# Moving both mixing stages ahead of both feed-forward stages, with a seven-product output projection

## What was changed

The order becomes: input and output projection of pair 0, the same of pair 1, and then the feed-forward of each pair. The output projection runs two of its eight units plainly and six in seven products over both tiles. Its result is scaled by the gain and stored to DRAM (mod); the residual is made later from mod and x, two chunks at a time: that of pair 0 beside the input projection of pair 1 (MIX_AT), that of pair 1 beside the first pair's gate and up products (CHAIN_AT). The squares of pair 1's x are made beside the input projection of pair 0 (NX_AT), and the operands of the next stage beside the output projection (SIDE). All column blocks of gate and up are in seven products for pair 0, and all but one (STD_F) for pair 1.

```diff
-STD_P = 3
+STD_F = 14
...
-GROUPS = [(kind, f) for f in range(STD_P, 22) for kind in ("g", "u")]
-NG = len(GROUPS)
-NEXT_AT = {n + 14 * t + 1: (t, 2 * n) for t in range(2) for n in range(8)}
+GROUPS = [[(f, kind) for f in order for kind in ("g", "u")]
+          for order in (list(range(22)), list(range(STD_F + 1, 20)) + list(range(STD_F)) + [20, 21])]
+NG = [len(order) for order in GROUPS]
+N_PLAIN = 2
+OUT_PLAIN = [(par, i) for par in range(2) for i in range(2 * N_PLAIN)]
+OUT_SEQ = list(OUT_PLAIN)
+for _u in range(N_PLAIN, 9):
+    if _u > N_PLAIN:
+        OUT_SEQ += [(1, 2 * _u - 1), (0, 2 * _u - 1)]
+    if _u < 8:
+        OUT_SEQ += [(0, 2 * _u), (1, 2 * _u)]
+OUT_POS = {par_i: n for n, par_i in enumerate(OUT_SEQ)}
+N_MO = 10
+SIDE = {n: list(range(5 * n - 10, 5 * n - 5)) for n in range(2, 6)}
+SIDE[6], SIDE[7] = list(range(20, 26)), list(range(26, 32))
+NX_AT = {2 + n: n for n in range(KC)}
+MIX_AT = {1 + n: n for n in range(KC)}
+CHAIN_AT = {2 + n: n for n in range(KC)}
...
+            def out_stat(p, u):
+                for par in range(2):
+                    b = bank("ost", p, par, keep=True) if u == 0 else ps("ost", p, par)
+                    q.wait_ge(dv.sem, dv.at("out_add", p, par, u))
+                    ones_mm(b[:], out_sq(u, par)[:, 0:TT], u == 0, u == 7).then_inc(mm.sem, mm.tick(("ost", p, par, u)))
+                    if u == 7:
+                        bank_ring.give("ost", p, par)
+
+            def out_p4(p, u):
+                q.wait_ge(dv.sem, dv.at("oc22", p, u))
+                product(ps("oa", p, u), quad(("out", p, u), 3), held8(OT4), False, ("oP4", p, u), ("unit", "out", p, u))
...
+                for u in range(N_PLAIN, 8):
+                    st, z = ("out", p, u), u % 2
+                    a = bank("oa", p, u)
+                    unit_ready(st)
+                    product(a, quad(st, 0), xgk(32), True, ("oP1", p, u))
+                    b = bank("ob", p, u)
+                    q.wait_ge(dv.sem, dv.at("oS1", p, u))
+                    q.wait_ge(dv.sem, dv.at("oT", p))
+                    product(b, SQ(z, 0), held8(OT1), True, ("oP5", p, u))
+                    if u > N_PLAIN:
+                        out_p4(p, u - 1)
+                    q.wait_ge(ac.sem, ac.at("os1", p, u))
+                    q.wait_ge(dv.sem, dv.at("oS2", p, u))
+                    product(a, SQ(z, 1), held8(OT2), False, ("oP6", p, u))
+                    if u == N_PLAIN:
+                        out_stat(p, 0)
+                    c = bank("oc", p, u)
+                    product(c, quad(st, 1), xgk(40), True, ("oP2", p, u))
+                    q.wait_ge(ac.sem, ac.at("os5", p, u))
+                    q.wait_ge(dv.sem, dv.at("oS4", p, u))
+                    product(b, quad(st, 0), lambda k: F0[:, k, :], False, ("oP3", p, u))
+                    q.wait_ge(ac.sem, ac.at("oh2", p, u))
+                    q.wait_ge(dv.sem, dv.at("oS3", p, u))
+                    product(a, quad(st, 2), held8(OT3), False, ("oP7", p, u))
+                    out_stat(p, u - 1)
...
+                    if p == 0 and n == 0:
+                        out_stat(1, 7)
+                    if p == 0 and n - 3 in CHAIN_AT:
+                        chain_stat(1, CHAIN_AT[n - 3])
...
             first_norm(0)
             for p in range(2):
                 in_stage(p)
-                out_tile(p, 0)
-                out_tile(p, 1)
-                std_tile(p, 0)
-                std_tile(p, 1)
+                out_stage(p)
+            for p in range(2):
+                if p == 1:
+                    std_tile(p, 0)
+                    std_tile(p, 1)
                 gu_fast(p)
...
+            def mixed_evac(p, par, i, src, *released):
+
+                u, e = divmod(i, 2)
+                if u >= 2:
+                    q.wait_ge(mm.sem, mm.at("ost", p, par, u - 2))
+                elif u == 1:
+                    q.wait_ge(mm.sem, mm.at("pst", p, 15, 1))
+                else:
+                    q.wait_ge(dv.sem, dv.at("y", p, 15))
+                act(AF.Square, out_sq(u, par)[:, e * TT:(e + 1) * TT], src, ("out_sq", p, par, i))
+                out = mo_take(p, par, i)
+                q.activation(out=out, in_=src, func=AF.Identity, scale=cst(C_G1 + i)).then_inc(
+                    ac.sem, ac.tick(("mo", p, par, i), *released))
...
+            def chain_x1(p, n):
+                par, m = divmod(n, 8)
+                km, kx = 2 * n % 4, (2 * n + 1) % 4
+                mo, x = chain_buf(p, km), chain_buf(p, kx)
                 q.wait_ge(ac.sem, ac.at("rs1", p, par))
-                q.wait_ge(ac.sem, ac.at("e", "out", p, par, 0))
-                chain_scale(p, par, 0)
-
-            def chain_x1(p, par, i):
-                if i + 1 < KC:
-                    q.wait_ge(ac.sem, ac.at("e", "out", p, par, i + 1))
-                    chain_scale(p, par, i + 1)
-                q.wait_ge(x_in[par][i // 2].sem, x_in[par][i // 2].at("x", 2 * p + par, i // 2, "r"))
-                q.wait_ge(dv.sem, dv.at("ms", p, par, i))
-                tt(xs(i, par), mov(i), xs(i, par), ALU.add, ("x1", p, par, i))
-
-            def chain_xf(p, par, i):
-                q.wait_ge(ac.sem, ac.at("rs2", p, par))
-                if par == 1:
-                    q.wait_ge(x1_out[1][i // 4].sem, x1_out[1][i // 4].at("x1", p, 1, i // 4))
-                q.wait_ge(dv.sem, dv.at("x1", p, par, i))
-                if par == 1 and i >= 1:
-                    q.wait_ge(dv.sem, dv.at("xf", p, 1, i // 2))
-                stt(xg(par, i), xs(i, par), cst(C_G2 + i), Tt[1][:], ALU.mult, ("xf", p, par, i))
-
-            def out_tile(p, par):
-                for i in range(KC):
-                    if par == 0 and i == 0:
-                        window_sums(p, 15)
-                        heads(p, 15)
-                        pools(p, 14)
-                    if par == 0 and i == 5:
-                        pools(p, 15)
-                    if par == 1 and i == 0:
-                        chain_start(p, 0)
-                    if par == 1 and 1 <= i < 9:
-                        chain_x1(p, 0, 2 * i - 2)
-                        chain_x1(p, 0, 2 * i - 1)
-                    if par == 1 and 11 <= i < 15:
-                        for x in range(4 * (i - 11), 4 * (i - 10)):
-                            chain_xf(p, 0, x)
-                    if i >= 1:
-                        acc_add("out", p, par, i - 1)
-                acc_add("out", p, par, KC - 1)
+                q.wait_ge(chain_in[km].sem, chain_in[km].at("cm", p, n))
+                tt(two(mo), two(mo), rs1v(p, par).unsqueeze(1).to_broadcast([128, 2, TT]), ALU.mult, ("ms", p, n))
+                q.wait_ge(chain_in[kx].sem, chain_in[kx].at("cx", p, n))
+                q.wait_ge(dv.sem, dv.at("ms", p, n))
+                tt(x, mo, x, ALU.add, ("x1", p, par, m))
...
+            def chain_add(p, n):
+                q.wait_ge(ac.sem, ac.at("chain_sq", p, n))
+                sq = chain_sq(p, n)
+                tt(sq[:, 0:TT], sq[:, 0:TT], sq[:, TT:2 * TT], ALU.add, ("chain_add", p, n))
...
+            def side(p, x):
+
+                (t, k), i = divmod(x, KC), x % 6
+                q.wait_ge(side_in[i].sem, side_in[i].at("side", p, x))
+                if p == 0:
+                    q.wait_ge(ac.sem, ac.at("x_rs2", t))
+                    q.wait_ge(mm.sem, mm.at("in_done", 0, 1))
+                    stt(xg(t, k), side_buf(x), cst(C_G0 + k), Tt[2 + t][:], ALU.mult, ("side", p, x), ("xg", 1, t, k))
+                else:
+                    q.wait_ge(ac.sem, ac.at("rs2", 0, t))
+                    q.wait_ge(mm.sem, mm.at("in_done", 1, 1))
+                    stt(xg(t, k), side_buf(x), cst(C_G2 + k), rs2v(0, t), ALU.mult, ("side", p, x), ("xf", 0, t, k))
...
+            for n in range(KC):
+                load_square(n)
+            out_stage(0)
+            chain(0)
+            out_stage(1)
+            chain(1)
```

More of the change, by code:

```diff
@@ L182 @@
 HALF = TT // 2
[L185 to L191, removed]
+HALVES = [(STD_F, e2) for e2 in range(2)]
 def unit_stages():
@@ L280, in build_program @@
         chunk_in = {i: count(f"chunk_in{i}") for i in range(8)}
-        next_in = [count(f"next_in{i}") for i in range(4)]
+        mo_out = [count(f"mo_out{i}") for i in range(N_MO)]
+        chain_in = [count(f"chain_in{i}") for i in range(4)]
+        square_in = [count(f"square_in{i}") for i in range(2)]
+        side_in = [count(f"side_in{i}") for i in range(6)]
         rs_io = [count(f"rs_io{i}") for i in range(2)]
@@ L307, in gt, with ot @@
             return Tt[gt_ring.of.get(key, 0)]
+        def ot(*key):
+            return Tt[ot_ring.of.get(key, 0)]
         def cst(c):
@@ L583, in stats @@
                         pool_mm(p, x)
+                    beside(p, s)
                 def plain(s, col):
@@ new lines, in block @@
+                        done = [("out", p, par, i)]
+                        if par == 1 and i % 2 == 1:
+                            done.append(("unit", *st))
```

(153 more changed lines are left out.)

761 lines of the change are left out of this document (399 added, 362 removed).

## The program it belongs to

```python
h = rms_norm(x, ln_mix_pre)
proj = einsum("bsd,de->bse", h, w_in)                 # 2048 -> 4096: B, C, u, v
y_conv = head_norm(B * conv3_causal(C * u))
y_pool = head_norm(group_linear(trailing_mean(v) - v)) * pool_scale
mix_out = concat(y_conv, y_pool) @ w_out              # 2048 -> 2048
x = x + rms_norm(mix_out, ln_mix_post)
hf = rms_norm(x, ln_ffn_pre)
ff = (silu(hf @ w_gate) * (hf @ w_up)) @ w_down       # 2048 -> 5632 -> 2048
x = x + rms_norm(ff, ln_ffn_post)
```

## The kernel as it stood

| | us |
|---|---|
| time, median of 3 runs (2422.7 to 2423.66) | 2423.42 |
| the profiled execution | 2422.85 |
| its span, slowest core | 2421.3 |
| spans of the 8 cores | 2418.2 to 2421.3 |
| TensorE busy | 2363.6 |
| VectorE busy | 1294.7 |
| ScalarE busy | 679.3 |

### One profiled run, no edit

The page is one execution under the profiler, slowest core; times in us unless marked ns, Lnnn a source line. Parts: engine busy times, 40 slices in busy tenths (PEclk is TensorE's granted clock), DMA queues, the critical chain, the costliest instruction groups (busy, mean ns, idle before and its releaser), DMA issues.

```text
span 2421.3 us, 31725 instructions; the slowest of 8 cores (2418.2 to 2421.3 us)
## 1 busy us (share of the span) xinstructions
PE 2363.6 (98%) x11371; PEld 1083.3 (45%) x11371; DVE 1294.7 (53%) x1922; ACT 679.3 (28%) x1250; POOL 147.4 (6%) x254
## 2 busy tenths in 40 slices
PE   6999999999999999999999999999999999999996
PEld 2444444444444444444444444444444444444445
DVE  5666547465455547333667772655545454552236
ACT  2233444133333221111223334432222222201133
POOL 0000000000000000000110000000000000000002
PEclk9999999999999999999999999999999999999998
DMA  9898668679898544867598736847444444456656
GB/s 213 136 133 114 225 216 186 114 136 151 135 145 143 101 85 92 169 142 230 153 167 138 122 100 230 216 115 132 87 87 88 87 87 87 79 109 138 190 198 140
DMA packets 74939, 339.92 MB, mean 140 GB/s; under 512 B 7968, under 2 KB 14368, under 8 KB 52256
## 3 DMA queue, kind: packets, MB, share of 16 engines
q0 software_dynamic: 35680, 240.14, 55.0%
q1 hardware_dynamic: 39104, 97.75, 12.5%
HBM read 466.31 MB, written 65.54 MB: 220 GB/s over the span
## 4 chain that ended last, share of the span: by engine, by line
PE 93%; DVE 4%; issue 2%; DMA 1%; ACT 1%; DVEq 0%; SPq 0%; ACTq 0%; POOLq 0%
PE bank L74 93%; DVE XG L80 1%; DVE F L80 1%; DVE unit L80 1%; DVE XG L86 1%; DMA unit<-wst_in 1%; DMA F<-xt 0%; ACT tt L77 0%; ACT F L77 0%; DVE F L86 0%; SPq L92 0%; DVE tt L80 0%; ACT L77 0%; DVEq L71 0%; DVE bank L80 0%
## 5 line engine op out<-in xcount | busy, mean ns | idle before, releaser
L74 PE MATMUL bank<-XG,unit 128*128 128x512 bf16 x8032 | 1767.0, 380 | 15.8 <-DVE XG L80 6.4
L74 PEld LDWEIGHTS bank<-XG,unit 128*128 128x128 bf16 x8032 | 785.1, 98 | 969.9 <-issue 32.2
L77 ACT ACTIVATE tt<-bank 128x512 f32<-128x512 f32 (+2 forms) x594 | 353.4, 597 | 1099.4 <-PE bank L74 944.8
L74 PE MATMUL bank<-F,unit 128*128 128x512 bf16 (+1 forms) x2640 | 559.2, 369 | 1.7 <-ACT F L77 1.3
L74 PEld LDWEIGHTS bank<-F,unit 128*128 128x128 bf16 x2640 | 258.0, 98 | 287.1 <-issue 4.0
L80 DVE TENSOR_TENSOR unit<-unit 128x1024 bf16<-128x1024 bf16 (+1 forms) x480 | 303.6, 669 | 54.0 <-PE bank L74 38.0
L80 DVE TENSOR_TENSOR bank<-bank,tt 128x512 f32<-128x512 f32 x152 | 106.4, 700 | 340.7 <-PE bank L74 340.7
L80 DVE TENSOR_TENSOR tt<-bank,tt 128x512 f32<-128x512 f32 x134 | 92.5, 691 | 190.8 <-PE bank L74 190.8
L80 DVE TENSOR_TENSOR F<-bank,tt 128x512 bf16<-128x512 f32 (+1 forms) x144 | 99.4, 691 | 116.5 <-PE bank L74 97.8
L77 ACT ACTIVATE tt<-F 128x512 bf16<-128x512 f32 (+2 forms) x155 | 92.3, 607 | 234.3 <-DVE F L80 194.7
L80 DVE TENSOR_TENSOR tt<-tt 128x512 f32<-128x512 f32 (+1 forms) x142 | 97.9, 690 | 103.5 <-ACT tt L77 97.7
(11 more groups left out here) (57 smaller groups left out, 575.3 us busy)
## 6 DMA issues: line engine op xcount, KB each, us to landing
unit<-wst_gu POOLq DMA_DIRECT2D x92, 1024.0 KB, 10.0
unit<-wst_in POOLq DMA_DIRECT2D x32, 1024.0 KB, 16.9
unit<-wo_bf POOLq DMA_DIRECT2D x32, 1024.0 KB, 9.2
unit<-wst_dp POOLq DMA_DIRECT2D x32, 896.0 KB, 10.6
unit<-wq_bf POOLq DMA_DIRECT2D x16, 1024.0 KB, 12.8
F<-xt SPq DMA_DIRECT2D x55, 256.0 KB, 6.4
F<-xt SPq DMA_DIRECT2D x27, 512.0 KB, 10.9
yT<-XG SPq DMA_DIRECT2D x22, 512.0 KB, 4.2
```

Of the source, the lines that this page charges most:

```text
L74: return self.engine.matmul(out, **kw) if self.engine is not None else Nothing()
L77: return self.engine.activation(**kw) if self.engine is not None else Nothing()
```

## Forecast, written ahead of the run

TensorE was taken to bound the kernel nearly everywhere, so time follows the count of 512-column matmuls: 2423.4 - 35.8 for 166 fewer + 6 for stalls = about 2394 us, range 2385 to 2411.

## Measured

Run time went up by 4.8%.

The changed kernel takes 2545.25 us (median), against 2423.54 us for the kernel before in the same comparison: a ratio of 1.048, 95% interval 1.043 to 1.054. It is slower by 4.8%. Medians given for the changed kernel and the experiments may count disturbed executions, ratios leave them out.

The account below looks back on a forecast made before the run.

Parts of the forecast that it names:

- The count of matmuls: Whole kernel: 96 fewer in output projection, 48 and 32 in gate and up, about 10 added; net 166 fewer, 35.8 us less.
- the allowance for stalls: Gate and up and input stages: 6 us allowed for stalls from added spills and reloads, with DMA the tighter resource.
- the DMA share would pass 1: First gate and up stage: share 0.87 already; some 25 MB of chain traffic replaces about 5 MB of x in about 200 us.
- the ring of prefetched weight units: First gate and up stage: prefetched units should absorb most of the DMA share passing 1.
- VectorE "still fits": Second input stage: VectorE's 140.73 of 205 us becomes about 180; it still fits, but waits get closer.
- its DMA share of 1.05 and 8.4 MB more: First input stage: DMA share is 1.05 in one stretch and 8.4 MB are added; covered by the 6 us for stalls.
- its saving: Output projection: 512 to 464 matmuls per pair, six of eight units at 56 instead of 64, 96 fewer in all.
- The way to slower: 32 chain steps: in-order VectorE waits for late loads, holding products 1.5 us or more each; 2435 us, slower 0.08.

## Review

### Why the prediction was wrong

It said 2394 us, and 0.87 for faster. The kernel took 2545. Below, the excess of a stage is its time less 0.2155 us for each of its 512-column matmuls, that is idle time of TensorE and time at the lower clock, as a median of the eight cores.

**The count of matmuls: right.** The forecast was 166 matmuls fewer at 0.2155 us, 35.8 us. The profile shows exactly 166 fewer, and where no chain step stands beside them (gate and up groups 21 to 43: 277.78 of 280 us busy) they still run at that rate.

**The step that failed is the allowance for stalls: 6 us, which were 144.** The forecast said that the DMA share would pass 1 in the first gate and up stage "until units fall behind", and that the ring of prefetched weight units should absorb most of it. The mean share there was 0.85 and did not pass 1, and TensorE waited for no weight unit there. What had no such ring were the transfers of the chain, the work on each pair's residual (scale, add x, store, square) that the change put beside the products. Their late landings, in steps with little slack, are the main cause and the largest single part of the loss: the changed kernel's first 21 gate and up groups had 52.9 us of excess, and with the eight DRAM-to-DRAM conversions of the down weights moved behind the chain, by one line, 14.0 us; the whole kernel went from a ratio of 1.048 to 1.029. Over the whole kernel some 94 of the 144 us are left then, which have the other causes below. A buffer of x is loaded again only after its square, one group later. From the sum in a step (868.6 us) to the issue of the next load (885.98 us) some 17 us pass, of the 24.6 us that two groups of 57 matmuls take. A load has about 7 us to land. Its median beside the conversions was 6.9 us, but single ones took up to 20.9 us. With the conversions away the median is 5.0 us and the longest 11.4 us, and the total of VectorE's waits for x falls from 74.4 to 14.5 us.

**Either side of that collision can be removed.** With the chain's steps at two in three groups and conversions left where they were, the excess was 16.0 us, although the loads were later (a median of 12.5 us for x, after 6.9); with the chain's reloads left out it was 14.7 us. With x copied to a scratch tensor instead of into the buffer, at no less traffic, the wait moved to the other load (65.2 us for the projected result) and nothing was gained; those copies took 28.9 us themselves, so this run does not say what the buffer of x alone is worth. So it is traffic together with the small slack of a step, and not the amount of VectorE work, which stayed the same (179 and 181 us in the window) when 36 us of its time vanished.

The Trainium skill says in "DMA: Bandwidth & Descriptors", section "Issuing engines are not separate DMA queues", that transfers started by the scalar, sync or gpsimd engine "will ultimately run on the same 16 DMA engines and interleave with each other". The runs agree: the chain's transfers are issued by SyncE and the conversions by GpSimd, and moving the latter out of that stretch brought the loads of the projected result from 10.7 to 6.7 us.

**The clock made gaps dearer, by a few us.** The forecast had no term for it. In gate and up groups 0 to 20 of pair 0 the mean granted clock was 0.93, and 0.98 when most of the gaps were gone. The granted clock counts the gaps too; what it cost the matmuls is seen in their busy time. For the same 1198 matmuls TensorE was busy for 270.04 us in the changed kernel and 264.66 us with late conversions, and 0.2155 us for each would be 258.2. So at most 12 and 7 us of the two windows are matmuls at the lower clock, and of the 36 us regained some 5 are of this kind and 31 are idle time.

**VectorE "still fits" in the second input stage: wrong in its use.** The forecast was 180 of 205 us. VectorE was busy 178.26 us, but in 254 us, and the stage had 31.1 us of excess where it had 1.3. A busy share said nothing about order: the chain step stands ahead of what the next product needs. With the two chain operations cut to 32 of 512 columns the excess fell by 8 us in the median, with the reloads left out it stayed at 27.1. Two parts can be told apart in the traces. One wait stands at the start of the stage and differs between cores, 1.7 to 9.4 us (on cores 1 to 5 and 7): there VectorE waits for loads of x for the operands of this stage, which the change put beside the output projection, and which took up to 21.8 us to land on the core with 9.4 us. The forecast had no term for them, and no run took them away. The rest, about 26 us, is the same within 3 us on these cores; it kept its size without the reloads, and also with the bank of the running sum not held, and fell to 14 us with the cut chain operations. So VectorE's work is some 12 of these 26 us, and the chain's transfers are not a part of them. The 14 us that stay are not explained.

**The first input stage: missed.** The forecast looked at its DMA share of 1.05 and 8.4 MB more. The loss was 16 us and another one: the running sum of squares, which the change put beside this stage, holds one of the eight PSUM banks, so that products need banks which ScalarE has not emptied. With the bank not held for twelve of the sixteen small matmuls the excess was 5.3 us on all eight cores, instead of 18.2, at the same work and a higher DMA share (0.89 instead of 0.83). The longest wait of the changed kernel there is for the bank of a finished sum, which the next product's small matmuls take while ScalarE has yet to read it:

```profile
223.66 1.43 PE L74 MATMUL bank<-xgh,unit 128*128 128x16 bf16 x48 [4.43 <-ACT tt L77]
```

**The output projection gave back its saving.** It has 96 matmuls fewer, 20.7 us, but on core 5 the two stages took 116.4 and 121.7 us after 118.6 and 118.1. Their excess rose from 1.8 and 1.3 to 11.7 and 18.0 us. Sums of squares and the unloading of banks by ScalarE, now two operations and a store for each, stand at their start and end; ScalarE ended 6.0 of the 8.8 us and 7.8 of the 12.6 us that TensorE waited in them on core 5. This is read from the trace and was not isolated by a run.

**Weight units did fall behind, but later.** In the first groups of pair 1 a weight unit took 35.3 us from issue to landing on core 5, beside the weight units and stores of GpSimd (DMA share 0.85 from 1687 to 1788 us, after 0.57 in the first 101 us of pair 1's seven-product groups before). TensorE waited 3.2 us there, and 4.9 to 9.2 us on cores 1 to 4 and 7. No run took this away: the excess of these groups was 11 to 14 us in every one.

**The way to slower was named, with a price too low.** The forecast gave 0.08 to slower, with 2435 us for this way: VectorE, in order, waits for a late load and holds the products by 1.5 us a step. The mechanism is right for the chain of pair 1; single waits of VectorE there were up to 16.1 us, against 16 steps beside pair 1's input projection, where the loads cost nothing that a run shows. It did not count banks, operands of the next stage, output stages or clock.

The parts, as excess over before in medians of cores: 51 us in gate and up groups 0 to 20 of pair 0 (of which the run with late conversions shows 39 to be the collision with them), 30 in the second input stage, 16 in the first, 27 in the output stages, some 9 in the first groups of pair 1, and about 11 elsewhere; together 144, less 36 us of matmuls. That makes 108 us on a median core. The slowest core lies 21 us behind the median one in the profiled execution (2550.6 and 2529.4 us); before, all eight lay within 3.1 us, and now they lie within 43 us. Part of this spread is core 2's clock of 0.81 in its first stretch, whose cause is open, and part the waits at the start of the second input stage.

### What to carry to other kernels

For work that is put beside a saturated engine, count the slack of each transfer, not its bytes: from the instruction that frees the buffer, wherever it stands in its engine's order, to the one that needs it. If that is near the median landing time, the main engine pays for the transfers that land later than the median, so keep bulk transfers that nobody waits for (here the conversions) out of that stretch, or give the steps more room. A PSUM bank held for a running sum also belongs in the sum: it takes one bank from every product of the stage.

### What the runs showed of the hardware

- Gaps of up to 10.2 us in the matmuls went with stretches at the lower clock: mean granted 0.93 over 310 us with gaps, 0.98 over 274 us without most of them, 1.00 in the groups with none. The same 1198 matmuls had TensorE busy for 270.04 and 264.66 us, where 0.2155 us for each would be 258.2.
- Beside the conversions, a DRAM-to-DRAM copy of 512 KB (28.9 us median) was slower than the load into on-chip memory that it replaced (6.9 us), and the loads of the projected result beside it went from 10.7 to 26.5 us. Beside the second input projection, without conversions, the same copies had a median of 8.1 us, and those loads 8.3 us after 8.0. A scratch copy is thus no neutral stand-in for a load in a stretch with conversions.
- A mean DMA share does not tell how late single transfers are: at 0.85, 0.81 and 0.91 the longest load of x took 20.9, 11.4 and 22.0 us.
